# Separate memory for 16 modulation chunks, spread weight copies, and loads ahead at both stage borders

### What is the reference?

```python
def layer(x, c, ...):
    sh1, sc1, g1, sh2, sc2, g2 = split(silu(c) @ w_mod + b_mod)     # w_mod 1024 x 6144
    h = rmsnorm(x, n1) * (1 + sc1) + sh1
    aq, ak, av, bq, bk, bv, ga, gb = split(h @ w_in)                # w_in 1024 x 4352
    # A: grouped-query attention (8 heads, 2 kv heads), rotary, over all latent keys and the context
    # B: neighbourhood attention, 8 x 16 window with a learned bias, and the context
    m = sigmoid(ga) * (a_o @ w_br_a) + sigmoid(gb) * (b_o @ w_br_b)
    x = x + g1 * (m @ w_out)
    h = rmsnorm(x, n2) * (1 + sc2) + sh2
    x = x + g2 * (square(relu(h @ w_mlp_in)) @ w_mlp_out)           # 1024 -> 4096 -> 1024
    return x
y = rmsnorm(layer(...), final_norm_g)       # also new keys and values of the prompts
```

### What does the change do?

- The modulation chunks, w_in, the gate, branch, output and MLP weights are laid out on the host so that each partition's part is one run of memory.
- The first 16 chunks get memory each: 12 in BTb and hT[1], 4 in PT. All their loads, and those of wB and wA, are issued at the start; the context load follows, and its transposes (CX) move into tile 0. The norms of tile 0 no longer wait for them.
- The chunks 16 to 47 are computed in tiles 1 to 7, five in a tile, instead of eight in each of tiles 0 to 3. The copies become 48 smaller ones, six in each of tiles 1 to 8.
- Stage 2 keeps PT for its probabilities, and memory is laid out so that QT0, wG, wR, wO, h2_0 fall on what the projections free. SP loads them when the projections of tile 9 are done (PRE), during the last attention of stage 1. PE and ACT enter stage 2 without the border's wait; ACT has it before its first gate.
- Stage 3's W1 parts, h3, GF, G2 are loaded during the end of stage 2 (K3, and after), W2 right after its last store. PE enters without the border's wait. The fill of stage 2's first 12 units is held back.

```diff
@@ first_stage
-    for t in range(4):
-        whole("CX", t)
     for fc in range(16):
         whole("M", fc)
@@
-                if i < 4 and p % 2 == 0 and p // 2 < 8:
-                    seq.append(("M", 16 + 8 * i + p // 2))
+                if i == 0 and 4 <= p < 8:
+                    seq.append(("CX", p - 4))
+                if 1 <= i <= 7 and p % 4 == 1 and 5 * (i - 1) + p // 4 < 32:
+                    seq.append(("M", 16 + 5 * (i - 1) + p // 4))
+                if 1 <= i <= 8 and p % 3 == 2 and p < 18:
+                    seq.append(("W", 6 * (i - 1) + p // 3))
@@
-            if i == 4:
+            if i == 9:
                 seq.append(("MOD2",))
@@
+        if i == 9:
+            steps.append(("PRE",))
@@ second_stage
-    per = (total - 32 * bonus) / n_units
-    given, used, qi = 0.0, 0, 0
+    per = (total - 31 * bonus) / (n_units - 12)
+    given, used, qi = -12 * per, 0, 0
@@
     for v in pend_v:
         steps.append(("V", v))
+    steps.append(("K3",))
@@ p1_act, norms
-                    else:
-                        e.wait_ge(fill_done, 4)
@@ p1_pool
+            for k in range(3):
+                e.dma_start(out=wm4[k].rearrange("p (f n) -> p f n", f=4),
+                            in_=w_mod[4 * k:4 * k + 4, :, :].rearrange("f p n -> p f n")).then_inc(wm4_ld[k], 16)
+            for k in range(4):
+                e.dma_start(out=PT[k][:, :, :].rearrange("p h n -> p (h n)"), in_=w_mod[12 + k, :, :]).then_inc(wm4_ld[3], 16)
+            for q in (1, 2, 0):
+                e.dma_start(out=wB[:, q, :, :].rearrange("p c n -> p (c n)"), in_=w_in_b[q, :, :]).then_inc(wB_ld[q], 16)
+                if q == 2:
+                    e.dma_start(out=wA[:, :, :].rearrange("p c n -> p (c n)"), in_=w_in_a[:, :]).then_inc(wA_ld, 16)
...
+                    if fc == 0:
+                        context()
                     if fc == 15:
                         e.wait_ge(fill_done, gidx[("M", 15)] + 1)
                         e.dma_start(out=BTb[:, :], in_=btab[:, :]).then_inc(bias_ld, 16)
-                    if fc >= 17 and fc + 1 < 48:
-                        e.wait_ge(fill_done, gidx[("M", fc - 1)] + 1)
+                        for k in range(2):
+                            one_chunk(16 + k)
+                    if 16 <= fc and fc + 2 < 48:
+                        e.wait_ge(fill_done, gidx[("M", fc)] + 1)
+                        one_chunk(fc + 2)
+                elif st[0] == "W":
+                    o, src, done = copies[st[1]]
+                    e.dma_start(out=o, in_=src).then_inc(done, 16)
@@ p1_sp
+                elif st[0] == "PRE":
+                    e.wait_ge(fill_done, len(groups))
+                    e.wait_ge(evicted, len(groups))
...
+                    e.dma_start(out=QT[0][:, :, :], in_=QTD[0, :, :, :]).then_inc(qt_ld[0], 16)
+                    e.wait_ge(wcp[0], 16 * 16)
+                    e.dma_start(out=h2[0][:, :, :], in_=HT1[8, :, :, :]).then_inc(h2_ld[0], 16)
+                    e.dma_start(out=wG[:, :, :], in_=WGd[:, :, :]).then_inc(wG_ld, 16)
+                    e.dma_start(out=wR[:, :, :], in_=WRd[:, :, :]).then_inc(wR_ld, 16)
+                    e.dma_start(out=wO[:, :, :], in_=WOd[:, :, :]).then_inc(wO_ld, 16)
@@ p2_pe
-            start2(e)
+            e.wait_ge(exp_done, len(units))
@@ p2_act
-            start2(e)
+            e.wait_ge(value_done, len(units))
...
+                    if k == 0:
+                        start2(e)
@@ p2_sp
+                elif st[0] == "K3":
+                    e.wait_ge(value2, 1152)
+                    e.wait_ge(wcp[1], 16 * 32)
+                    e.dma_start(out=W1[0][:, :, :], in_=W1d[0, :, :, :]).then_inc(w1_ld[0], 16)
+                    e.wait_ge(hm_st, 48)
+                    e.dma_start(out=h3[0][:, :, :], in_=HT2[0, :, :, 0:256]).then_inc(h3_ld[0], 16)
+                    e.dma_start(out=GF[:, :], in_=bcast(gf, 0, 1024)).then_inc(g3_ld, 16)
+                    e.dma_start(out=G2[0][:, :], in_=bcast(GMOD, 2048, 1024)).then_inc(g3_ld, 16)
...
+                    if n == 11:
+                        e.wait_ge(fill2, g2idx[("BB", 7, 7)] + 1)
+                        e.wait_ge(mt_ready, 80)
+                        e.dma_start(out=W1[1][:, :, :], in_=W1d[1, :, :, :]).then_inc(w1_ld[1], 16)
...
+                    if m == 7 and s == 1:
+                        for q in (2, 3):
+                            e.dma_start(out=W1[q][:, :, :], in_=W1d[q, :, :, :]).then_inc(w1_ld[q], 16)
...
+            for q in range(4):
+                e.dma_start(out=W2[q][:, :, :], in_=W2d[q, :, :, :]).then_inc(w2_ld[q], 16)
@@ p3_pe
-            start3(e)
+            e.wait_ge(exp2, 1152)
+            e.wait_ge(acc_free, 64)
```

More of the change, by code:

```diff
@@ L367, in build @@
     cT = din("cT", [128, 16])
-    w_mod = din("w_mod", [1024, 6144])
+    w_mod = din("w_mod", [48, 128, 1024])
     bmodT2 = din("bmodT2", [128, 96])
@@ L371, in build @@
     n2T2 = din("n2T2", [128, 16])
-    w_in = din("w_in", [1024, 4352])
+    w_in_b = din("w_in_b", [3, 128, 4096])
+    w_in_a = din("w_in_a", [128, 6144])
+    w_gate = din("w_gate", [128, 16384])
     gqk = din("gqk", [640])
     btab = din("btab", [128, 8 * 9 * 128])
[L375 to L379, removed]
+    w_br = din("w_br", [128, 8192])
+    w_out = din("w_out", [128, 8192])
+    w1 = din("w1", [4, 128, 8192])
+    w2 = din("w2", [4, 128, 8192])
     gf = din("gf", [1024])
@@ L452, in mods @@
             return MODS[:, which, c * 2 + v:c * 2 + v + 1]
+        wG_ld, wR_ld, wO_ld = sem("wG_ld"), sem("wR_ld"), sem("wO_ld")
+        g1_ld, g1_half = sem("g1_ld"), sem("g1_half")
+        qt_ld = [sem("qt_ld%d" % k) for k in range(2)]
+        h2_ld = [sem("h2_ld%d" % k) for k in range(2)]
         end_pe, end_act, end_dve, end_pool, end_sp = [sem("end_" + x) for x in ("pe", "act", "dve", "pool", "sp")]
         ld_const = sem("ld_const")
-        w_copy = sem("w_copy")
+        wcp = [sem("wcp_merge"), sem("wcp_mlp")]
         groups, steps, units = first_stage()
@@ L470, in build @@
         VA = sbuf(kvs, "VA", [128, 36, 192], BF16)
+        PT = [sbuf(kvs, "PT%d" % k, [128, 2, 512], BF16) for k in range(4)]
         s1 = ExitStack()
         wA = sbuf(s1, "wA", [128, 8, 768], BF16)
[L473 to L476, removed]
+        wB = sbuf(s1, "wB", [128, 3, 8, 512], BF16)
         hT = [sbuf(s1, "hT%d" % k, [128, 8, 512], BF16) for k in range(2)]
@@ L479, in build @@
         xn = [sbuf(s1, "xn%d" % k, [128, 1024], BF16) for k in range(4)]
-        QTB = [sbuf(s1, "QTB%d" % k, [128, 4, 512], BF16) for k in range(2)]
-        PT = [sbuf(s1, "PT%d" % k, [128, 2, 512], BF16) for k in range(4)]
         qf = [sbuf(s1, "qf%d" % k, [128, 640], F32) for k in range(2)]
@@ L486, in build @@
         QN = [sbuf(s1, "QN%d" % k, [128, 640], BF16) for k in range(2)]
+        stg = [sbuf(s1, "stg%d" % k, [128, 512], F32) for k in range(2)]
+        KTB = sbuf(s1, "KTB", [128, 4, 2048], BF16)
+        VB = sbuf(s1, "VB", [128, 16, 4, 192], BF16)
+        BTb = sbuf(s1, "BTb", [128, 9216], BF16)
+        QTB = [sbuf(s1, "QTB%d" % k, [128, 4, 512], BF16) for k in range(2)]
         QTs = sbuf(s1, "QTs", [128, 4, 512], BF16)
@@ L492, in build @@
         ao = [sbuf(s1, "ao%d" % k, [128, 512], BF16) for k in range(2)]
-        stg = [sbuf(s1, "stg%d" % k, [128, 512], F32) for k in range(2)]
         stx = sbuf(s1, "stx", [128, 40, 3], F32)
@@ L508, in build, with first_chunk @@
         BT = BTb[:, :].rearrange("p (h e q) -> p h e q", h=8, e=9)
-        wm4 = [BTb[:, k * 4096:(k + 1) * 4096].rearrange("p (c n) -> p c n", c=8) for k in range(2)]
+        wm4 = [BTb[:, k * 4096:(k + 1) * 4096] for k in range(2)] + [hT[1][:, :, :].rearrange("p c n -> p (c n)")]
+        def first_chunk(fc):
+            if fc < 12:
+                a = wm4[fc // 4][:, fc % 4 * 1024:fc % 4 * 1024 + 1024]
+            else:
+                a = PT[fc - 12][:, :, :].rearrange("p h n -> p (h n)")
+            return a.rearrange("p (c n) -> p c n", c=8)
         QTs2 = BTb[:, 0:2048].rearrange("p (j n) -> p j n", j=4)
@@ L514, in build @@
         VP2 = BTb[:, 2560:3328].rearrange("p (t n) -> p t n", t=4)
-        ckt = [xn[k] for k in range(4)]
+        ckt = [QTB[k // 2][:, k % 2 * 2:k % 2 * 2 + 2, :].rearrange("p a n -> p (a n)") for k in range(4)]
         x_ld = [sem("x_ld%d" % k) for k in range(2)]
         rope_ld = [sem("rope_ld%d" % k) for k in range(4)]
-        wm4_ld = [sem("wm4_ld%d" % k) for k in range(2)]
+        wm4_ld = [sem("wm4_ld%d" % k) for k in range(4)]
         wm_ld = [sem("wm_ld%d" % k) for k in range(2)]
-        ctx_ld, wB_ld, wA_ld, bias_ld, gq_ld = [sem(x) for x in ("ctx_ld", "wB_ld", "wA_ld", "bias_ld", "gq_ld")]
+        ctx_ld, wA_ld, bias_ld, gq_ld = [sem(x) for x in ("ctx_ld", "wA_ld", "bias_ld", "gq_ld")]
+        wB_ld = [sem("wB_ld%d" % k) for k in range(3)]
         fill_done, score_done, value_done = sem("fill_done"), sem("score_done"), sem("value_done")
@@ L577, in p1_pe @@
```

(122 more changed lines are left out.)

33 lines of the change are left out of this document (10 added, 23 removed).

### Where does the old version spend its time?

The page is one execution under the profiler, slowest core; times in us unless marked ns, Lnnn a source line. Parts: engine busy times, 40 slices in busy tenths (PEclk is TensorE's granted clock), DMA queues, the critical chain, the costliest instruction groups (busy, mean ns, idle before and its releaser), DMA issues.

```text
span 3735.8 us, 60564 instructions; the slowest of 8 cores (3711.9 to 3735.8 us)
## 1 busy us (share of the span) xinstructions
PE 3330.6 (89%) x19706; PEld 1673.7 (45%) x19996; DVE 1414.2 (38%) x2540; ACT 1939.3 (52%) x2581; POOL 716.2 (19%) x605
## 2 busy tenths in 40 slices
PE   1599799998599999999999999973899999999998
PEld 0244344444133333333333333332566766676675
DVE  1355455567225354453534435342221221121121
ACT  1065466664588888888888888800221221221221
POOL 3222222220001111010111101021222222222222
PEclk9799899999699999999999999987899999999999
DMA  9744636991402111010111101016211110110110
GB/s 146 96 89 82 101 55 98 140 154 64 178 1 69 40 41 68 29 63 28 52 46 35 68 24 63 12 57 208 97 47 39 57 57 35 52 57 35 51 57 24
DMA packets 153080, 253.45 MB, mean 68 GB/s; under 512 B 58960, under 2 KB 100560, under 8 KB 147920
## 3 DMA queue, kind: packets, MB, share of 16 engines
q1 hardware_dynamic: 84672, 203.41, 16.8%
q0 software_dynamic: 68112, 46.14, 10.7%
HBM read 217.00 MB, written 103.83 MB: 86 GB/s over the span
## 4 chain that ended last, share of the span: by engine, by line
PE 75%; DVE 7%; issue 6%; DMA 6%; ACT 4%; POOL 1%; SPq 1%; DVEq 0%; ACTq 0%; POOLq 0%
PE PS L1113 31%; PE PS L1451 29%; PE PS L561 14%; DMA stg<-w_mod 3%; ACT P L1195 2%; DMA GF<-gf 1%; DMA AOA<-AOAd 1%; DVE bst L1255 1%; PE PS L1160 0%; DVE tt L1236 0%; ACT PT L705 0%; DVE ao L874 0%; DVE CP L866 0%; DVE RR L1302 0%; SPq L1577 0%
## 5 line engine op out<-in xcount | busy, mean ns | idle before, releaser
L1195 ACT ACTIVATE P<-PS 128x1024 bf16<-128x1024 f32 x1152 | 1116.9, 1022 | 258.1 <-PE PS L1113 255.4
L1451 PE MATMUL PS<-h,W 128*128 128x256 bf16 x5120 | 567.1, 274 | 49.5 <-ACT rl L1501 31.0
L1113 PE MATMUL PS<-P,VA 128*128 128x512 bf16 x2251 | 586.3, 380 | 7.3 <-DVE CO L1296 4.3
L1451 PEld LDWEIGHTS PS<-h,W 128*128 128x128 bf16 x5120 | 503.0, 98 | 114.4 <-issue 50.1
L1451 PE MATMUL PS<-W,UT 128*128 128x512 bf16 x2500 | 549.4, 379 | 3.2
L1501 ACT ACTIVATE rl<-PS 128x512 f32<-128x512 f32 x320 | 191.4, 599 | 581.3 <-PE PS L1451 534.6
L705 ACT ACTIVATE PT<-PS 128x1024 bf16<-128x1024 f32 (+3 forms) x400 | 319.9, 842 | 290.5 <-PE PS L561 288.9
L1113 PE MATMUL PS<-QT,KTA 64*128 64x512 bf16 x2304 | 373.0, 384 | 34.0 <-ACT P L1195 16.7
L1451 PEld LDWEIGHTS PS<-W,UT 128*128 128x128 bf16 x2560 | 250.5, 98 | 297.8
L1113 PE MATMUL PS<-h,wG 128*128 128x512 bf16 x1232 | 335.6, 384 | 22.9 <-DMA h<-HT 14.0
L1113 PEld LDWEIGHTS PS<-P,VA 128*128 128x128 bf16 x2304 | 224.9, 98 | 274.7 <-issue 8.9
(11 more groups left out here) (140 smaller groups left out, 3236.3 us busy)
## 6 DMA issues: line engine op xcount, KB each, us to landing
X<-x SPq DMA_DIRECT2D x40, 512.0 KB, 2.9
x<-X SPq DMA_DIRECT2D x20, 1024.0 KB, 7.3
xt<-xs SPq DMA_DIRECT2D x32, 512.0 KB, 3.8
xr<-xs SPq DMA_DIRECT2D x32, 512.0 KB, 4.2
ys<-x SPq DMA_DIRECT2D x32, 512.0 KB, 3.1
HT<-hT SPq DMA_DIRECT2D x10, 1024.0 KB, 7.7
h<-HT SPq DMA_DIRECT2D x10, 1024.0 KB, 5.5
HT<-hm SPq DMA_DIRECT2D x10, 1024.0 KB, 3.9
```

The source lines that it names most:

```text
L1113: return e.matmul(out, lhsT=l, rhs=r, start=first, stop=last, skip_group_check=True)
L1195: e.activation(out=P2[u % 4][:, :, :].rearrange("p h q -> p (h q)"), in_=PS[:, u % 2 * 1024:u % 2 * 1024 + 1024], func=AF.Exp, scale=0.125 ...
L1451: return e.matmul(out, lhsT=l, rhs=r, start=first, stop=last, skip_group_check=True)
```

### What were the times without the change?

| | us |
|---|---|
| median of 3 runs | 3739.19 (3735.65 to 3739.83) |
| profiled execution, its own time | 3737.39 |
| span of the profiled core (slowest of 8: 3711.9 to 3735.8) | 3735.8 |
| PE busy | 3330.6 (89%) |
| ACT busy | 1939.3 (52%) |
| DVE busy | 1414.2 (38%) |
| POOL busy | 716.2 (19%) |
| DMA on the chain that ended last | 6% of the span |
| mean granted TensorE clock of that core | 0.965 |

### What did the forecast say?

PE was taken to bound nearly the whole span (89% busy), standing still for loads in four places. Start 50, tile 3 18, smaller chunk waits 5, first border 34, second 48: 155 us won, so 3584 us, range 3540 to 3635.

### Did it help?

Faster: a run takes 1.5% less time than it did.

The kernel after takes 3683.88 us (median of 4 runs), beside 3737.51 us for the kernel before on the same chip: ratio 0.985, 95% interval 0.9832 to 0.9867. It is faster by 1.5%, some 54 us, and not by the 155 us forecast.

The account below looks back on a forecast made before the run.

Parts of the forecast that it names:

- the first border: Entry to stage 2: from 970 us until loads land at 1005.8 us little runs; scores start near 968, 34 us won.
- later MOD2 adds nothing: Off PE's path: fewer waits of GpSimd and the later gate vector store (MOD2) were taken to add nothing.
- loading the weights during the last prompts: End of stage 1: with weights loaded then, scores start once ACT is free near 968 us; 34 us won.
- The second border: Entry to stage 3: full work could begin near 2566 us, not 2628.2; 62 us less 14 already done, 48 won.
- The start: Tile 0: the queue's 20.4 MB take an estimated 97 us; tile 0 ends near 135 us, not 185, 50 us less.
- tile 3: Tile 3: chunks queue behind copies, 27 us of the chain; with both spread, 18 us won.
- The strongest way to the other side: Tiles 1 to 8: 32 later chunks wait some 6 us more behind copies; 190 us come back, about 3775 us.

### Why was the prediction wrong?

The sign was right and the size was not: 155 us were forecast, 54 measured (49.4 between the mean spans of the profiled executions). The main cause is the first border, forecast at 34 us won and measured at 41.3 us lost (from the last HT1 store to the first HT2 store 428.0 us instead of 386.7). Two transfers that the change put ahead of the last attention stores of stage 1 did most of it, and the larger part is the one the forecast put at nothing: 30.7 us for storing the gate vectors there number by number, 5.3 us net for loading the weights ahead of the stores.

**The step "later MOD2 adds nothing" failed, and cost about 30 us.** MOD2 writes the four gate vectors to DRAM as 4096 single numbers of 4 bytes. Before, this happened behind tile 4: tiles took 79 us between their HT1 stores (the stores of the normed tiles) there, and the one right behind MOD2 79 to 80 on four cores and 86 to 92 on their four neighbours, so 7 to 13 us went on half of the cores. The change put it behind tile 9, where the stores of new keys and attention results run through two buffers each and hold VectorE and then PE. With the same bytes stored as runs of 8 numbers (in the wrong order, to see the cost alone), at the same place, the kernel took 3653.8 us instead of 3682.4, and the whole difference lay between the last HT1 store and the first exponential (136.4 us instead of 167.1). With single numbers stored behind tile 7 instead, the cost only moved: the tail got 37 us shorter and the part up to the last HT1 store 35 us longer, 3685.1 us in all.

**The step of loading the weights during the last prompts, with no cost set against it, failed too, and turned a gain into a small loss.** The forecast had the scores of stage 2 start as soon as ScalarE is free; it looked at what the load would no longer hold up, not at what would stand behind it. The 9.5 MB run at 300 to 450 GB/s, and a store of 128 KB issued right after them waits some 30 us; the two `ao` buffers hand that wait to VectorE and PE. With the gate vectors stored in runs, loading early took 19.4 us from stage 1 and won 14.1 us in stage 2; with the loads behind the last store the kernel was 4.9 us faster (3648.9 us against 3653.8). Even then the stretch from the last HT1 store to the first HT2 store took 391.9 us, 5 more than in the kernel before; where these go is not shown. Which queue the loads are on matters less than that they run at all: with the gate vectors stored behind tile 7 and with wG, wR and wO on GpSimd's queue the stretch to the first exponential was 123.4 us, against 130.1 on one queue and 115.3 with the loads behind the stores.

**The term of the first border was also oversized.** 34 us were taken for the time from about 970 us, the end of stage 1, to 1005.8 us, where the chain's load landed and its PE work began. But the first exponential of stage 2 had started at 979.9 us on that core: scores already ran while the weights landed. What could be had in the stretch up to the first HT2 store is estimated from the parts: 9.6 us from the issue of the last attention store (970.3 us) to that exponential, and 8.3 us in the stretch behind it (269.2 to 260.9). That is 18 us, half of the forecast, before any cost.

**The second border: right mechanism, 30.6 us instead of 48.** The waits of PE for its inputs went, but VectorE waits for both gate vectors before its first square, and the second one is issued behind 8 MB of W2: 29.8 us on the chain. The forecast counted on PE's inputs alone and did not ask what stood behind W2's load. With W2 issued behind that vector, 14.9 us more were won in this stretch (3669.5 us in all), and then W2 itself ended last, 32.7 us on the chain. So about 15 of the 17 missing us were order; the rest is not taken apart.

**The start and tile 3: forecast 73 us, measured 61.6.** The start gave less: the second HT1 store came 42 us earlier on the mean of the cores (183.2 to 141.4 us) where 50 were expected. The context transposes moved into tile 0 wait for the context at the end of the queue: 37.8 us of the chain, landed at 93.2 us. The forecast's 97 us for the queue held; the end of tile 0, forecast at 135 us, came between 135 and 146 us by core. Tile 3 gave more, 26 us instead of 18: the waits for modulation chunks behind copies are gone, PE busy 55.5 of 60 us there. Tiles 4 and 6, with five chunks each now and none before, took 82 us instead of 79. The strongest way to the other side, 32 chunks held back by copies in every tile, did not come: from the second on the HT1 stores are 80 to 84 us apart on every core.

The sum by parts: 155 forecast; 11.4 missing up to the last HT1 store, 75.3 at the first border, 17.4 at the second, 1.6 in stage 2; some 49 left.

What stays open: why the single numbers of one core slow its own later transfers and those of its neighbour (the traces show when, not where in the memory system), whether their size or their count does it, since both changed together when they were stored in runs, and how much less a tail with more `ao` buffers would lose. None of this was tried.

### What carries over to other kernels?

A transfer that is moved to an earlier time is moved ahead of something. List what is issued after it and what has to land before a buffer comes free; a bulk load ahead of small stores with two buffers behind them costs part of its own length (14.8 and 19.4 us here for a load that ran 27 us), and on another queue still more than half of that. Before moving a transfer of many tiny pieces, count its descriptors, not its bytes: 16 KB in 4096 pieces cost 30 us in one place and 0 to 13, by core, in another. Stored in runs each of the four transfers landed in 1.5 us; what it takes to bring the gate vectors into an order that allows runs was not tried. At a border take the time of the first real work of the next stage from the trace, not the end of the longest wait.

### What did the runs show of the hardware?

- Single numbers of 4 bytes, 4096 per core, took some 10 us to write on core 6 of the kernel after (884 to 894 us), and the 4 KB packets behind them took over 2 us each on average until 902 us, against 0.3 us from 905 us on; in these 20 us the core's DMA engines moved 1 to 50 GB/s. The same 16 KB in runs of 32 bytes landed in 1.5 us per transfer.
- This crosses from a core to its neighbour (0 and 1, 2 and 3, 4 and 5, 6 and 7), though neither's output has anything to do with the other's. With the words behind tile 7, one core of each pair wrote 98% of them in 12 to 14 us; the other needed 46 to 52 us, and the stores of new values of the first waited 46 to 47 us meanwhile. In the kernel before, where they stand behind tile 4, it was 12 to 14 us on one core of each pair and 26 to 35 us on the other. Both by each core's own time.
- The granted clock was 0.50 (1.2 GHz) in the 35 us in which PE stood still at the first border, and still 0.56 in the 30 us after it, in which PE was busy for 15.9 us.
